# A hybrid encoder layer on one core: the m-LSTM stage with gate rows spread by DMA, masks on GpSimd, and the gates projected as 16 extra fill columns

**Trace summary.** One profiled execution on the slowest core, in us unless ns is written; L12 is line 12 of the kernel. 1 busy time (PEld: TensorE's weight loads), 2 busy tenths in 40 slices (PEclk: granted clock), 3 DMA queues, 4 the chain that ended last, 5 costly groups with the idle time before them and its releaser, 6 DMA issues.

```text
span 2497.8 us, 52634 instructions
## 1 busy us (share of the span) xinstructions
PE 2380.1 (95%) x22262; PEld 2200.0 (88%) x22262; DVE 1946.7 (78%) x2338; ACT 1698.1 (68%) x2389; POOL 260.2 (10%) x191
## 2 busy tenths in 40 slices
PE   7999999989979589999999999999999999999997
PEld 5778887866758479999999999999999999999997
DVE  4626665426953589999999899999998999999986
ACT  6324444344443268888888888888888888888885
POOL 3331111200131000000000000000000000000000
PEclk9999999988989889999999999999999999999999
DMA  4122111220043479999999999999999999999993
GB/s 127 34 66 76 46 47 39 78 82 1 2 158 112 183 256 372 349 364 361 347 381 345 357 373 345 368 361 347 378 350 354 376 342 369 362 349 372 353 358 127
DMA packets 337182, 628.72 MB, mean 252 GB/s; under 512 B 13492, under 2 KB 66900, under 8 KB 336820
## 3 DMA queue, kind: packets, MB, share of 16 engines
q1 hardware_dynamic: 329284, 607.11, 68.5%
q0 software_dynamic: 7664, 18.25, 3.7%
HBM read 599.39 MB, written 25.85 MB: 250 GB/s over the span
## 4 chain that ended last, share of the span: by engine, by line
PE 61%; issue 3%; DVE 1%; DMA 0%; POOL 0%; POOLq 0%; ACT 0%
PE ps L1871 27%; PE ps L1899 13%; PE ps L1877 13%; PE ps L1905 6%; PE ps L1916 1%; PE ps L1853 1%; DVE wlo L2037 0%; DMA out_rows<-yr,idxT 0%; DVE vals L2045 0%; DVE index L2048 0%; DVE aff L2047 0%; POOL out_rows L1822 0%; POOL xg L1812 0%; POOLq L1791 0%; PE ps L1837 0%
## 5 line engine op out<-in xcount | busy, mean ns | idle before, releaser
L2037 DVE TENSOR_TENSOR wlo<-raw,whi 128x2048 bf16<-128x2048 f32 (+1 forms) x436 | 963.8, 2223 | 57.6 <-ACT whi L1943 54.8
L1943 ACT ACTIVATE whi<-raw 128x2048 fp32r<-128x2048 f32 (+1 forms) x436 | 804.9, 1859 | 37.6 <-PE ps L1905 37.6
L1871 PE MATMUL ps<-xx,whi 128*128 128x264 f32 x4512 | 615.8, 289 | 4.7 <-DVE xx L2088 4.7
L1871 PEld LDWEIGHTS ps<-xx,whi 128*128 128x128 f32 x4512 | 563.9, 189 | 4.9 <-DVE xx L2088 4.9
L1877 PE MATMUL ps<-xb,wlo 128*128 128x132 bf16 x4512 | 312.9, 221 | 0.0
L1899 PE MATMUL ps<-hx,whi 128*128 128x264 f32 x2256 | 312.4, 290 | 0.0
L1899 PEld LDWEIGHTS ps<-hx,whi 128*128 128x128 f32 x2256 | 283.9, 189 | 0.0
L1877 PEld LDWEIGHTS ps<-xb,wlo 128*128 128x128 bf16 x4512 | 263.2, 97 | 13.7
L2037 DVE TENSOR_TENSOR wlo_last<-raw,whi_last 128x2048 bf16<-128x2048 f32 (+1 forms) x108 | 240.6, 2228 | 13.2 <-ACT whi_last L1943 13.2
L1953 ACT ACTIVATE low<-ps 128x264 f32<-128x264 f32 x352 | 137.7, 391 | 135.6 <-PE ps L1877 121.7
L1943 ACT ACTIVATE whi_last<-raw 128x2048 fp32r<-128x2048 f32 (+1 forms) x108 | 201.5, 1865 | 9.3 <-PE ps L1905 9.3
(11 more groups left out here) (249 smaller groups left out, 3593.4 us busy)
## 6 DMA issues: line engine op xcount, KB each, us to landing
raw<-in_w_gate SPq DMA_DIRECT2D x80, 2048.0 KB, 12.7
raw<-in_w_up SPq DMA_DIRECT2D x80, 2048.0 KB, 10.3
raw<-in_w_down SPq DMA_DIRECT2D x64, 2048.0 KB, 10.9
raw<-in_w_down SPq DMA_DIRECT2D x32, 1536.0 KB, 8.2
raw<-in_w_gate SPq DMA_DIRECT2D x16, 1024.0 KB, 8.8
raw<-in_w_up SPq DMA_DIRECT2D x16, 1024.0 KB, 11.5
vw<-in_w_in SPq DMA_DIRECT2D x32, 256.0 KB, 3.3
w<-in_w_in SPq DMA_DIRECT2D x12, 512.0 KB, 5.6
```

What stands on the lines that cost most here:

```text
L1871: pe.matmul(banks(b + i)[:, 0:2 * C2], w[:, k, i * P:(i + 1) * P], xx[:, k], start=(k == 0), stop=False, skip_group_check=True)
L1943: nc.scalar.activation(shaped(whi[n % R_SPLIT], u), unit_raw(raw, ex, u), ACT.Copy).then_inc(hi_ready, 1)
L2037: nc.vector.tensor_tensor(shaped(wlo[n % R_SPLIT], u), unit_raw(raw, ex, u), shaped(whi[n % R_SPLIT], u).bitcast(F32), ALU.subtract).then_ ...
```

**Starting point.**

| | us |
|---|---|
| three runs, median | 2499.01 |
| profiled execution, its own time | 2499.62 |
| span of its records | 2497.8 |
| TensorE busy | 2380.1 (95%) |
| VectorE busy | 1946.7 (78%) |
| ScalarE busy | 1698.1 (68%) |
| GpSimd busy | 260.2 (10%) |

**Task.**

```
h = RMSNorm(x); z = h @ w_in                      # 1024 -> 3600 columns
group A: differential attention, 4 heads          # columns 0..1535
group B: bidirectional m-LSTM, 4 heads            # q,k 1024, v 512, output gate 512, 16 gates
    q,k = silu(conv3(z_qk)); per head, forward and backward:
    D[t,s] = b[t] - b[s] + i[s]   (b = running sum of log sigmoid(f); s <= t, or s >= t backward)
    W = exp(D - m[t]);  S = (q k^T) * W;  h[t] = sum_s S[t,s] v[s] / max(|sum_s S[t,s]|, exp(-m[t]))
    hm = RMSNorm(h_fw + h_bw) * sigmoid(z_o)
x = x + concat(A, B) @ w_out
x = x + ExpertChoiceSwiGLU(RMSNorm(x))            # 16 experts, 66 tokens of each group per expert
```

**Modification.**

- The 16 gate columns lie behind the output gate's in w_in. The first fill block now is the output gate's second half with the gates, 272 columns wide (`width(hb)`); its four `vw` pieces have 272 columns, so that the fourth buffer reaches into a weight slot of the v projection and its load waits for that. VectorE copies the 16 columns of each of the nine fills to `gz`, and at the attention's last step nine transposes (`turn_gates`) bring them into the form that `features(0)` left.
- The rows become columns (`turn_rows`, `colt`, `em`) in `project`, behind `features(6)`.
- Two rows of each unit are stored to DRAM, and `load_spr(u)` reads a unit's rows back to all 128 partitions; the first two loads stand at the end of `project`, ahead of the block's end, and the nine loads of `MV` move behind it.
- `mask(u)` makes the masked diagonals of a whole unit, on GpSimd; the column is added in ScalarE's exp as its bias.
- Scores have two PSUM banks (4, 0), sums three (2, 3, 6). ScalarE works one step ahead (`weigh(s + 1)` in step s).
- `divide` becomes `divisors` (three instructions on VectorE), `halve` (ScalarE) and `add_half` (VectorE). The output steps come one step later.

```diff
-    halves = [OFF_MV, OFF_MV + 256, OFF_MO, OFF_MO + 256] + [OFF_MQK + 256 * i for i in range(4)]
+    halves = [OFF_MO + 256, OFF_MO, OFF_MV, OFF_MV + 256] + [OFF_MQK + 256 * i for i in range(4)]
-    GATE_PARTS = {N: range(0, 3), N + 1: range(3, 6), N + 2: range(6, KD)}
...
+    def width(hb):
+        return 256 + 16 if hb == 0 else 256
...
-            for v in range(NV):
+            for v in (0, 1, 2, 4):
                 load_v(sp, v)
             for i in range(N_QK, N_Z):
                 c = i - N_QK
+                if c == NZ - 1:
+                    sp.wait_ge(w_used, (UB - 1) * (len(blocks) - 1) + 1)
+                    load_v(sp, 3)
...
+            sp.wait_ge(rows_ready, 1)
+            sp.dma_start(unit_rows.rearrange("u (d t) -> u d t", d=2), rowt[:, 0:2, :]).then_inc(rows_stored, 16)
             sp.wait_ge(mix_stored, 16 * TILES)
+            sp.wait_ge(rows_stored, 16)
             sp.wait_ge(zT_done, 2 * HEADS + 1)
-            for c in range(NZ):
-                src = zv_rows[1, ZCOL[c]:ZCOL[c] + ZROWS[c], :].rearrange("p (h d) -> p h d", h=HEADS)
-                sp.dma_start(MV[0:ZROWS[c], c, :, 0:HD], src).then_inc(e["mv_loaded"], 16)
+            for u in range(2):
+                e["load_spr"](sp, u)
...
+        def load_spr(sp, u):
+            sp.dma_start(spr[u % 2][:], unit_rows[u:u + 1, :].to_broadcast([P, 2 * T])).then_inc(spr_loaded[u % 2], 16)
...
+            def turn_gates():
+                pe.wait_ge(f_read, NZ)
+                pe.wait_ge(s_exp, 2 * N)
+                for c in range(NZ):
+                    mm = pe.transpose(banks(0, 16)[:, PZ + ZCOL[c]:PZ + ZCOL[c] + ZROWS[c]], gz[0:ZROWS[c], c, :],
+                                      ident[0:ZROWS[c], 0:ZROWS[c]])
+                mm.then_inc(zT_done, 1)
...
+                if x == TURN_ROWS:
+                    turn_rows()
...
                 if f >= 3:
                     dve.wait_ge(z_stored[f % 3], 16 * (NZ // 3 + f // 3))
+                if f < NZ:
+                    nc.vector.tensor_copy(gz[0:R, f, :], banks(7, R)[:, 256:256 + 16])
...
@@ mlstm, SP
+            for c in range(NZ):
+                src = e["zv_rows"][1, ZCOL[c]:ZCOL[c] + ZROWS[c], :].rearrange("p (h d) -> p h d", h=HEADS)
+                sp.dma_start(MV[0:ZROWS[c], c, :, 0:HD], src).then_inc(e["mv_loaded"], 16)
             sp.dma_start(mixT[:, 0:HEADS], e["mix_rows"]).then_inc(e["mix_loaded"], 16)
+            for u in range(2, len(units)):
+                sp.wait_ge(ew_ready, NC5 * (u - 1))
+                e["load_spr"](sp, u)
@@ TensorE
-                if n >= 1:
-                    pe.wait_ge(p_ready, n)
+                if n >= 2:
+                    pe.wait_ge(p_ready, n - 1)
...
-                if n >= 2:
-                    pe.wait_ge(n_read, n - 1)
+                if n >= 3:
+                    pe.wait_ge(n_read, n - 2)
@@ GpSimd
+            def mask(u):
+                pool.wait_ge(spr_loaded[u % 2], 16 * (u // 2 + 1))
+                if u >= 2:
+                    pool.wait_ge(ew_ready, NC5 * (u - 1))
+                for d in range(2):
+                    nc.gpsimd.tensor_tensor(dg[u % 2][0:N_META, T * d:T * d + N_META], spr[u % 2][0:N_META, T * d:T * d + N_META],
+                                            causal[0:N_META, d, 0:N_META], ALU.add)
+                    to, src = (x[u % 2][:, T * d + N_META:T * (d + 1)].rearrange("p (c n) -> p c n", n=P) for x in (dg, spr))
+                    ins = nc.gpsimd.tensor_tensor(to, src, causal[:, d].unsqueeze(1).to_broadcast([P, NC5 - 1, P]), ALU.add)
+                ins.then_inc(dg_ready, 1)
...
-            for o in range(len(outs)):
-                norm_out(o)
+            mask(0)
+            mask(1)
+            for s in range(LAST):
+                u, c = divmod(s, NC5)
+                if c == 0 and 1 <= u and u + 1 < len(units):
+                    mask(u + 1)
+                if s - 9 in outs:
+                    norm_out(outs.index(s - 9))
@@ ScalarE
+            def halve(n):
+                act.wait_ge(den_ready, n + 1)
+                if u == HEADS:
+                    act.wait_ge(hg_ready, c + 1)
+                nc.scalar.activation(hm[0:R, c, h * HD:(h + 1) * HD], banks(SUMS[n % 3], R)[:, 0:HD], ACT.Copy,
+                                     scale=den[n % 2][0:R, 0:1]).then_inc(half_ready, 1)
+            weigh(0)
             for s in range(LAST):
-                if s < N:
-                    weigh(s)
+                if s + 1 < N:
+                    weigh(s + 1)
+                if 0 <= s - 7 < N:
+                    halve(s - 7)
@@ VectorE
-                step(nc.vector.tensor_copy(d[:, 0:2], s[:, :, HD]))
-                step(nc.vector.scalar_tensor_tensor(d[:, 2:4], d[:, 0:2], -1.0, d[:, 0:2], ALU.mult, ALU.max))
-                step(nc.vector.tensor_tensor(d[:, 4:6], d[:, 2:4], em[0:R, :, c, u], ALU.max))
-                step(nc.vector.reciprocal(d[:, 6:8], d[:, 4:6]))
-                step(nc.vector.tensor_scalar(out, s[:, 0, 0:HD], d[:, 6:7], None, ALU.mult))
+                step(nc.vector.scalar_tensor_tensor(d, s, -1.0, em[0:R, :, c, u], ALU.mult, ALU.max))
+                step(nc.vector.tensor_tensor(d, d, s, ALU.max))
+                nc.vector.reciprocal(d, d).then_inc(den_ready, 1)
```

More of the change, by code:

```diff
@@ L263, in project @@
     V8 = heads("V8", [P, NZ - 1, HALF])
-    mid = Map(nc, base, A_V + 2 * A_SLOT, A_V + NW * A_SLOT)
+    mid = Map(nc, base, A_V + 16 * sum(VW[:4]), A_V + NW * A_SLOT)
     q_hi = mid("q_hi", [P, HEADS, TZ], F32R)
-    prob = [[mid(f"prob{i}{j}", [P, T]) for j in range(2)] for i in range(2)]
+    prob = [[(e["fifth"] if i and j else mid)(f"prob{i}{j}", [P, T]) for j in range(2)] for i in range(2)]
     diffT = [mid(f"diffT{i}", [P, NC5, P]) for i in range(2)]
@@ L696, in _, with turn_rows @@
+            def turn_rows():
+                pe.wait_ge(rows_ready, 1)
+                pe.wait_ge(oT_read, TILES)
+                for k in range(4):
+                    for c in range(NC5):
+                        at = (k * NC5 + c) * 8
+                        mm = pe.transpose(banks(3, CROWS[c])[:, at:at + 8], rowt[:, 2 + k, CCOL[c]:CCOL[c] + CROWS[c]],
+                                          ident[0:8, 0:8])
+                mm.then_inc(col_done, 1)
             for f in range(F_LEAD):
@@ L725, in _ @@
                     pe.wait_ge(zp_ready, x - 2)
-                features(x, range(KD))
+                features(x)
+                if x == TURN_ROWS:
+                    turn_rows()
         @block.scalar
@@ L911, in _ @@
                         v += 1
+                if j == TURN_ROWS:
+                    act.wait_ge(col_done, 1)
+                    for k, dst in ((0, colt), (2, em)):
+                        for c in range(NC5):
+                            R = CROWS[c]
+                            src = banks(3, R)[:, 0:4 * NC5 * 8].rearrange("p (k c u) -> p k c u", k=4, c=NC5)[:, k:k + 2, c]
+                            ins = nc.scalar.activation(dst[0:R, 0:2, c], src, ACT.Copy if k == 0 else ACT.Exp,
+                                                       scale=1.0 if k == 0 else -1.0)
+                    ins.then_inc(col_ready, 1)
                 if j == 4:
@@ L1196, in turn_out @@
                     pe.wait_ge(hT_read, o)
-                else:
-                    pe.wait_ge(col_ready, 2)
                 for h in range(HEADS):
@@ L1203, in _ @@
             for s in range(LAST):
-                if s == 0:
-                    spread(0)
                 if s < N:
                     scores(s)
-                if s % NC5 == 2 and s // NC5 + 1 < len(units):
-                    spread(s // NC5 + 1)
                 if 0 <= s - NC5 < N:
                     sums(s - NC5)
-                if s - 10 in outs:
-                    turn_out(outs.index(s - 10))
+                if s - 11 in outs:
+                    turn_out(outs.index(s - 11))
         @block.gpsimd
@@ L1247, in _ @@
[L1247 to L1255 removed]
+            act.wait_ge(e["col_ready"], 1)
             def weigh(n):
                 u, c, R, t = where(n)
[L1260 to L1261 removed]
+                a, w = spr[u % 2], ew[n % 2]
+                act.wait_ge(spr_loaded[u % 2], 16 * (u // 2 + 1))
@@ L1308, in _ @@
             step = chained(dve, dve_step)
[L1309 to L1319 removed]
+            dve.wait_ge(e["col_ready"], 1)
             def apply(n):
```

246 lines of the change are left out of this document (101 added, 145 removed).

**Predicted.** The prediction took single-bank waits, spread and VectorE to bound the stage, with TensorE close behind. Its terms, -9.4 + 1.9 + 1.4 - 16.2 - 23.4 - 1.2 = -46.9, gave 2452 us, range 2441 to 2469.

**After the run.** Change in run time: -1.8%.

The changed kernel takes 2453.48 us (median of four runs, 2452.77 to 2459.43) where the kernel before takes 2498.53 (four runs, 2497.83 to 2499.29): a ratio of 0.9824, 95% interval 0.9812 to 0.9835. Its profiled execution took 2452.77 (span 2451.0), 46.85 less than before's 2499.62; by the medians it is 45.05 less. The forecast was 2452 with 46.9 less.

The account below looks back on a forecast made before the run.

Parts of the forecast that it names:

- fills: Nine attention fills, each 16 columns wider, plus gz copies and a late weight piece: +1.9 us.
- gates at the attention's end: Gate product slices leave the attention's end, so the last output transposes come earlier: -9.4 us, bounds 0 and 11.
- `turn_rows`: 20 added transposes inside the features, which are TensorE's alone: between 1.0 and 1.96 us, taken +1.4.
- F to the first `sums`: From the last feature product's end (F) to first sums: 33.2 us becomes 17, set by MV; saving 16.2.
- the run to the 36th `sums`: From first sums to the 36th's end: 120.4 us becomes 97 at TensorE's 2.61 a step, -23.4.
- the tail to the block's end: After the 36th sums, GpSimd's five norm_out and the chain around them: 23.25 us becomes 22, -1.2 in the sum.
- The step reaches TensorE's pace: Rival, ordinary steps and output phase: ScalarE's waits or VectorE set 2.75 to 3 a step, 2464 us; chance 0.12.
- The output phase was to cost 5: First output phase: five turn_out, ScalarE at 3.3 and gate_out waiting behind mask(6) and norm_out(1) add 5 us.
- The start does not stay long: Rival, first unit: TensorE stays at 1.2 GHz or MV comes late, first sums at +25, 2460 us; chance 0.09.
- the masks hold VectorE: Rival, per-step operations: GpSimd's masks block VectorE even where it reads PSUM, costing some 12 us, 2464; chance 0.05.
- The price of 2.3: First unit: breaking the skill's rule by putting mask(0) on GpSimd costs some 2.3 us once.
- Row loads: Rival, units 2 to 7: loads exceed their 11.4 us slack and delay units, 2523 us at 35 a load; chance 0.05.

Follow-up runs that it names:

- e11: Changed kernel with 22 of 30 products of sums in a unit, the others left out: 2439.45 us, ratio 0.9756.
- e6: Changed kernel with five of the nine MV loads issued before the block's end, behind the two row loads: 2456.41 us, ratio 0.9826.
- e8: Kernel before with only 18 of the 72 gate products, all in the first of three slots: 2491.64 us, ratio 0.9971.
- e1: Changed kernel with one PSUM bank for the scores in place of two: 2468.65 us, ratio 0.9882.
- e3: Changed kernel with ScalarE making the weights of tile s in step s, not of tile s + 1: 2459.19 us, ratio 0.9839.
- e2: Changed kernel with two PSUM banks for the sums in place of three: 2589.0 us, ratio 1.0345.
- e7: Changed kernel with gain g_ml multiplied into MO once, leaving norm_out one GpSimd operation in place of two: 2451.58 us, ratio 0.9806.
- e12: Changed kernel with the edits of e7 and e6, mask(0) on VectorE, three hn buffers, turn_out in two banks in the tail: 2448.08 us, ratio 0.9791.
- e5: Changed kernel with all masks of a unit on VectorE in place of GpSimd: 2457.36 us, ratio 0.9828.

**Why the prediction was right.**

| term | forecast | measured |
|---|---|---|
| projection up to the first fill | 0 | -1.8 (190.83 to 189.07) |
| fills | +1.9 | +2.5 (first fill to the scores of unit 37: 215.05, then 217.53) |
| gates at the attention's end | -9.4 | -8.6 |
| `turn_rows` | +1.4 | +1.4 (93.92, then 95.29, from the last output transposes to F) |
| F to the first `sums` | -16.2 | -16.4 |
| the run to the 36th `sums` | -23.4 | -24.1 (545.80 to 642.1 is 96.3) |
| the tail to the block's end | -1.2 | -0.3 (642.1 to 665.0) |
| behind it | 0 | +0.5 |
| sum | -46.9 | -46.85 |

**The large terms held.** TensorE's own 2.61 is the pace, as e11 shows by making it shorter; the start went from five steps in series to `MV` and the last `apply` almost at once (e6); the gate slices held the attention (e8). Of the start one thing was otherwise than said: the `apply` of the first unit waited for `scores` at 1.2 GHz (0.84 and 0.85 at 541.72 and 543.48), not for ScalarE's exps.

**What had bound the run was read wrong in part.** The prediction named single-bank waits, `spread` and VectorE. TensorE in two steps of the kernel before, one with `spread` (L1164) and one without:

```profile
575.15 1.05 PE L1174 MATMUL ps<-MQK 128*128 128x264 f32 x4
576.14 2.04 PE L1164 MATMUL ps<-rowt,ident 8*128 8x264 f32 x8
578.02 1.70 PE L1188 MATMUL ps<-MV,pw 16*128 16x129 f32 x12
579.55 1.05 PE L1174 MATMUL ps<-MQK 128*128 128x264 f32 x4
580.54 1.80 PE L1188 MATMUL ps<-MV,pw 16*128 16x129 f32 x12
582.17 1.06 PE L1174 MATMUL ps<-MQK 128*128 128x264 f32 x4
```

A step without `spread` took 2.62 there too (579.55 to 582.17), with one bank for the scores and ten operations on VectorE, and a step with it 4.40. From the first `sums` (568.7) up to 634 TensorE never waits. What fell away are six `spread` of 1.88 (576.14 to 578.02), 11.3 in all; four stretches at a granted 0.50 (568.7 to 573.4, 593.9 to 597.3, 611.0 to 617.8, 648.5 to 651.9), 18.3 in all, in which TensorE was busy throughout, so about half of that, 9.2; and TensorE's waits for VectorE from 634 on, 4.7 against the 0.83 that are left. These add up to 24.4, an estimate, for 24.1. So the forecast stood on the right floor, TensorE's own 2.61, but the second score bank (e1), ScalarE's step ahead (e3) and the shorter work of VectorE are worth nothing in an ordinary step, and the third bank for the sums only makes up for the longer chain of `divisors`, `halve` and `add_half` (e2), since with the old `divide` two banks had sufficed. VectorE was busy for 58% where near 70% had been expected. A kernel before in which `spread` alone is replaced was not run.

**Four small ones were off, and cancel.** The fills cost 0.6 more than said: the wider price per product was right, but the second leading fill waited 1.72 for VectorE's copies of the first, where it had waited 0.51. They stood behind an operation with two SBUF inputs, which took 3.09 (190.38) beside GpSimd's of 2.43 (189.94), and 1.24 in the kernel before. The gates gave 0.8 less: without the slices TensorE has gaps, and for some of the last transposes and values it had the lower clock (0.83 from 420 to 430). The tail gave 0.9 less: it was priced by GpSimd's two operations and a guess for the rest; e7 and e12 show what the rest is. And the projection, in which only the load of one weight piece moved, came out 1.8 shorter in this profile; with starts up to 193.33 in other profiles of the same program up to there, that is scatter. Without it the sum would be -45.1, which is also the difference of the medians. That the profile hit the forecast within 0.1 is luck.

**The rivals.** The step reaches TensorE's pace. The output phase was to cost 5 and cost about 3.5: 2.4 are the five `turn_out` on TensorE, and 1.0 is the wait at 606.93, which comes from the mask of unit 6 ahead of the second `norm_out` on GpSimd, as the prediction had it; without that mask operation there (e5) or with half of `norm_out` (e7) the step of 4.18 takes 3.16. The start does not stay long, although the clock is low for most of it. In the m-LSTM the masks hold VectorE only where it has two SBUF inputs: `gate_out` at 613.70 took 1.93 for 0.68, and the operations that read PSUM were not held, nor `sum_out` with one SBUF input (0.69 at 604.84). The Trainium skill says so of two SBUF inputs (SBUF — State Buffer, "SBUF: two separate sides"), and the trace agrees. The Trainium skill's rule against elementwise work on GpSimd (GPSIMD Engine Reference, "4.1 Engine selection") agrees on the speed, 1.27 for 0.67. The price of 2.3 that the prediction put on it follows from no row; it was 1.0 at the first `apply` (9.67 against 8.64 in e5), which `MV` hid, and 0.6 in the output phase. Row loads were further from being the bound than worked out: the slack left out ScalarE's lead of a step.

**What to carry to other kernels.**

Ask first whether the busiest engine waits at all. Where it runs back to back, as TensorE did here in the ordinary steps, take work off it (`spread`); a second buffer is worth nothing there and pays where neighbours are missing, at the start and where outputs come on top (e1). If a change makes the chain longer that frees a buffer, it needs one more (e2). Price a gap in TensorE's work with the clock: time what stands beside it at both levels, since at 1.2 GHz the products beside the gap took 1.96 for 1.05 and 3.21 for 1.80. And where two engines could share a task with operands in SBUF, leave it whole on one of them: split over both, it delayed the first `apply` by 1.3 (e12).
